# Moving half of the samples' keys to VectorE, reordering the choice of blocks, and fetching pages, output weights and mixed rows earlier

### What is the reference?

```python
def nsa_core(q, qpos, kc, vc, ks, vs, kw, vw, kpos, gates):
    s_c = einsum(q, kc) * scale                      # 127 compressed keys
    p_c = masked_softmax(s_c, cvalid)
    o_c = einsum(p_c, vc)
    p_sel = block_importance(p_c.sum(heads), ns)     # 32 blocks of 64 tokens
    cur = qpos // SEL_BLOCK                          # 64
    valid = j <= cur
    forced = valid & ((j == 0) | (j > cur - SEL_LOCAL))
    score = where(forced, inf, where(valid, p_sel, -inf))
    _, idx = top_k(score, 16)                        # SEL_TOPN
    o_s = attention over the tokens of the chosen blocks, up to qpos
    o_w = attention over the last 512 tokens
    return gates[..., 0:1] * o_c + gates[..., 1:2] * o_s + gates[..., 2:3] * o_w

# trunk_layer
out = concatenate([y_a, y_b, y_c, y_d], -1) @ w_out
x = x + ada_gate * out
```

### What does the change do?

In `stage_gather`, `("pe", 0)` and the `bias` steps move from among turns 3 to 8 to the places behind the first two eighths of the first layer; the mixed pieces move two slots back; the `stage` step stands behind turn 7, without the bias sum. SP fetches its halves of pages 4 to 7 ahead of the parameters and extra rows; ACT issues its 12 loads behind turn 3.

In `stage_choice`, `qf`, `cs` and `mx` get three buffers, normalise and turn go to s-3, values to s-4. The gate weights are fetched behind the third and fourth query tile, each with its own semaphore, and from s = 4 each step has one gate product. Query blocks 0 to 7 have at most 16 valid key blocks, so only blocks 8 to 15 sum their probabilities (`k.pg`) and are ranked; the others' bias is set to zero. The gates' sum comes behind the ranking, and with it the store of the gates.

In `stage_attention`, SP fetches the pages of samples 0, 1, 4 and 5, 16 transfers each, behind the query tiles 3, 7, 11 and 15. In the samples' attention only 2, 6, 3 and 7 are fetched. Samples 0 to 3 and the windows keep their way over PE (24 batches); the copies to `kT` go to ACT. For samples 4 to 7, DVE spreads the query over a diagonal, PE multiplies it by ones (two products of 512 columns) so that all partitions hold it, ACT copies it, and DVE multiplies and sums the keys as they lie, 4 pages at a time. PE adds the chosen blocks' bias (`bias_mm`, 16 products) and DVE one addition. SP then fetches four weight tiles and two tiles of mixed rows for `stage_output`, which has four weight buffers.

The diff, cut to its core:

```diff
-    order = [("turn", t) for t in range(4)] + [("pe", 0)] + [s for n in range(4) for s in (("turn", 4 + n), ("bias", n))] + [("stage", 0)]
+    order = [("turn", t) for t in range(8)] + [("stage", 0)]
+    SHIFT = 2
...
-            order.append(("mix", gi * 8 + n))
+            at = gi * 8 + n
+            if at < SHIFT:
+                order += [("pe", 0), ("bias", 0)] if at == 0 else [("bias", 1), ("bias", 2), ("bias", 3)]
+            else:
+                order.append(("mix", at - SHIFT))
...
         def _(sp):
+            fetch(sp, 0, NB, 2 * NB)
             for i in range(2):
...
                         raw_copy(a.copy, t).then_inc(z["rcp"], 1)
+                        if t == 3:
+                            loads()
...
+                if b in (2, 3):
+                    n = b - 2
+                    sp.dma_start(w_g[:, n], k.io["w_ada"][0].rearrange("(k p) n -> p k n", p=P)[:, :, 2 * D + n * GT:2 * D + (n + 1) * GT]).then_inc(gw_in[n], 16)
...
-            for s in range(NC + 3):
-                for step, b in ((scores, s - 1), (turn, s - 2), (values, s - 3)):
+            for s in range(NC + 4):
+                for step, b in ((scores, s - 1), (turn, s - 3), (values, s - 4)):
                     if 0 <= b < NC:
                         step(b)
-                if s == 8:
-                    pe.wait_ge(z["gw_in"], 32)
-                if 8 <= s < 8 + KT:
-                    gate(s - 8)
+                if s >= 4:
+                    gate(s - 4)
...
+                if b >= FREE:
+                    dve.wait_ge(z["probs"], b + 1)
+                    v.tensor_reduce(k.pg[:, b - FREE, 1:1 + M], c.rearrange("p h c -> p c h"), AX.X, ALU.add).then_inc(z["seen"], 1)
...
             v.tensor_scalar(e, rest[:, :, :], -2e38, NEG, ALU.is_gt, ALU.mult).then_inc(z["chosen"], 1)
+            v.memset(k.biasT[HD:HD + NBLK, 0:FREE * P], 0.0)
+            dve.wait_ge(z["gate_mm"], 1)
+            dve.wait_ge(z["gb_in"], 16)
+            v.tensor_tensor(gates[:, 0:GT], k.ps[0:NS + 1, 0, :], b_gate[:, 0:GT], ALU.add)
+            v.tensor_tensor(gates[:, GT:D], k.ps[0:NS + 1, 1, :], b_gate[:, GT:D], ALU.add).then_inc(z["gate_sum"], 1)
             dve.wait_ge(z["bias_tr"], 1)
...
+                if qb % 4 == 3:
+                    n = EARLY[qb // 4]
+                    landed = sem(f"early_pages{n}")
+                    for g in range(PAGES):
+                        load_page(k, sp, n, g, landed)
...
+        batches = [("sel", n, b4) for n in range(N0) for b4 in range(4)] + [("win", n, 0) for n in range(NS)]
...
         def scalar_part(act):
+            for half in range(2):
+                act.wait_ge(z["wide"], half + 1)
+                nc.scalar.copy(wide_q[:, 2 * half:2 * half + 2].rearrange("p n h d -> p (n h d)"), k.ps[:, 2, :]).then_inc(z["wide_cp"], 1)
             act.wait_ge(z["ex"], 1)
...
+            for half in range(2):
+                pe.wait_ge(z["spread"], 1)
+                if half:
+                    pe.wait_ge(z["wide_cp"], 1)
+                m.matmul(k.ps[:, 2, :], one[0:HD, :], spread_q[:, 2 * half:2 * half + 2].rearrange("k n h d -> k (n h d)"),
+                         start=True, stop=True).then_inc(z["wide"], 1)
             pe.wait_ge(z["cp0"], 2)
...
+            for g in range(PAGES):
+                last = m.matmul(B4[:, :, g, :], kT[HD:HD + NBLK, g * P:(g + 1) * P], qT[HD:HD + NBLK, N0:NS, :], start=True, stop=True)
+            last.then_inc(z["bias_mm"], 1)
...
+            for i in range(ND):
+                n = N0 + i
+                wait_pages(dve, n)
+                for b4 in range(4):
+                    tile, c = prods[:, b4 % 2], 4 * i + b4
...
+                    link(v.tensor_tensor(tile, at.rearrange("p g (o d) -> p g o d", o=1).broadcast_to([P, 4, H, HD]),
+                                         wide_q[:, i].rearrange("p (o h) d -> p o h d", o=1).broadcast_to([P, 4, H, HD]), ALU.mult))
+                    link(v.tensor_reduce(part[:, i, 4 * b4:4 * b4 + 4, :], tile, AX.X, ALU.add))
...
             fetch(sp, 0)
+            for i in range(NWO):
+                load_w_out(k, sp, i, sem(f"w_out_in{i}"))
+            for t in range(2):
+                load_y(k, sp, t, sem(f"first_y{t}"))
```

More of the change, by code:

```diff
@@ L1255, in stage_gather, with fetch @@
         bank_a, bank_b = k.ps[:, 0, :], k.ps[:, 7, :]
-        def fetch(eng, half):
-            for u in range(NB, 4 * NS):
+        def fetch(eng, half, first, upto):
+            for u in range(first, upto):
                 eng.wait_ge(z["ktr"], u - NB + 1)
@@ L1834, in _ @@
                     stage()
+                elif step == ("bias", 3):
+                    bias_sum()
                 elif step[0] == "second":
@@ L1957, in _ @@
             act.wait_ge(z["va_done"], 1)
-            for s in range(NC + 3):
-                for step, b in ((exps, s - 1), (probs, s - 2), (share, s - 3)):
+            for s in range(NC + 4):
+                for step, b in ((exps, s - 1), (probs, s - 3), (share, s - 4)):
                     if 0 <= b < NC:
@@ L1992, in normalise @@
-                link(v.tensor_reduce(pg[:, b, 1:1 + M], c.rearrange("p h c -> p c h"), AX.X, ALU.add))
-            for s in range(NC + 3):
-                for step, b in ((normalise, s - 2), (mask, s - 1)):
+                if b >= FREE:
+                    dve.wait_ge(z["probs"], b + 1)
+                    v.tensor_reduce(k.pg[:, b - FREE, 1:1 + M], c.rearrange("p h c -> p c h"), AX.X, ALU.add).then_inc(z["seen"], 1)
+            for s in range(NC + 4):
+                for step, b in ((normalise, s - 3), (mask, s - 1)):
@@ L2420, in pool_values @@
             def pool_values(b, G, v):
+                if b == 0:
+                    for n in range(N0, NS):
+                        wait_pages(pe, n)
                 pe.wait_ge(z["exd2"], b + 1)
@@ L2480, in _ @@
             last.then_inc(z["cp0"], 1)
+            dve.wait_ge(z["cp0"], 1)
+            for n in range(ND):
+                last = v.tensor_tensor(spread_q[:, n], k.ident[0:HD, 0:HD].rearrange("k (o d) -> k o d", o=1).broadcast_to([HD, H, HD]),
+                                       qT[0:HD, N0 + n, :].rearrange("k (h o) -> k h o", o=1).broadcast_to([HD, H, HD]), ALU.mult)
+            last.then_inc(z["spread"], 1)
             v.tensor_copy(newT[:, :, :].rearrange("d i n -> d (i n)"), k.ps[0:HD, 6, Q:2 * Q]).then_inc(z["cp0"], 1)
```

266 lines of the change are left out of this document (150 added, 116 removed).

### Where does the old version spend its time?

How to read it: one execution, slowest core, us unless ns; L and a number is a source line. 1 busy time by engine, 2 the same in 40 slices (tenths; PEclk the granted TensorE clock), 3 DMA queues, 4 the chain that set the end, 5 groups by cost and what they waited for, 6 DMA issues and landing times. The chain is left out here.

```text
span 2119.4 us, 24335 instructions
## 1 busy us (share of the span) xinstructions
PE 1888.1 (89%) x8663; PEld 1347.0 (64%) x8663; DVE 1066.8 (50%) x2180; ACT 617.2 (29%) x1112; POOL 148.8 (7%) x256
## 2 busy tenths in 40 slices
PE   6699999999999999929996848899999977877999
PEld 1588878877877787626556533444454457775886
DVE  1377538755864685435465665555555322213332
ACT  3324443434343432214212512233333310002110
POOL 2101110000000000022300000000000021000000
PEclk9799999999999999958996757999999965557999
DMA  7537555545454644326213000000000032005431
GB/s 242 181 119 235 181 193 203 183 144 185 159 196 168 195 167 156 119 83 180 75 45 98 24 21 16 10 11 11 5 11 1 0 111 76 18 13 192 137 131 57
DMA packets 139671, 230.60 MB, mean 109 GB/s; under 512 B 14439, under 2 KB 91913, under 8 KB 139080
## 3 DMA queue, kind: packets, MB, share of 16 engines
q1 hardware_dynamic: 110677, 158.88, 23.5%
q0 software_dynamic: 17296, 56.70, 7.4%
q10 hardware_dynamic: 11579, 13.48, 2.0%
HBM read 175.27 MB, written 56.15 MB: 109 GB/s over the span
## 5 line engine op out<-in xcount | busy, mean ns | idle before, releaser
L613 PE MATMUL ps<-h_hi,w_hi 128*128 128x512 f32 x832 | 341.6, 411 | 0.6 <-DMA w_lo<-split_weights 0.6
L615 PE MATMUL ps<-h_lo,w_hi 128*128 128x512 f32 x832 | 325.4, 391 | 0.0
L614 PE MATMUL ps<-h_hi,w_lo 128*128 128x512 f32 x832 | 325.1, 391 | 0.0
L2151 PE MATMUL ps<-pT,values 128*65 128x512 f32 x412 | 216.3, 608 | 0.0
L2213 ACT ACTIVATE pT<-ps 128x512 f32<-128x512 f32 x206 | 123.0, 597 | 294.5 <-PE ps L2138 196.2
L2293 DVE TENSOR_REDUCE part_max<-ps 128x1 f32<-128x512 f32 (+3 forms) x272 | 143.1, 557 | 123.0 <-PE ps L2166 49.1
L955 DVE SCALAR_TENSOR_TENSOR c_acc<-c_u,par,c_acc 128x512 f32<-128x512 f32 x240 | 180.2, 751 | 6.8
L613 PEld LDWEIGHTS ps<-h_hi,w_hi 128*128 128x128 f32 x832 | 157.3, 189 | 36.8 <-issue 7.3
L614 PEld LDWEIGHTS ps<-h_hi,w_lo 128*128 128x128 f32 x832 | 157.3, 189 | 36.2 <-issue 6.3
L615 PEld LDWEIGHTS ps<-h_lo,w_hi 128*128 128x128 f32 x832 | 156.7, 188 | 34.0
L1375 PE MATMUL ps<-rawT,x_in 128*128 128x254 f32 (+1 forms) x320 | 137.5, 590 | 0.0
(11 more groups left out here) (594 smaller groups left out, 3138.9 us busy)
## 6 DMA issues: line engine op xcount, KB each, us to landing
w_hi<-split_weights SPq DMA_DIRECT2D x78, 512.0 KB, 3.7
w_lo<-split_weights SPq DMA_DIRECT2D x78, 512.0 KB, 4.6
w_raw<-in_w_in SPq DMA_DIRECT2D x26, 512.0 KB, 4.5
split_weights<-w_hi POOLq DMA_DIRECT2D x26, 512.0 KB, 5.5
split_weights<-w_lo POOLq DMA_DIRECT2D x26, 512.0 KB, 6.2
x_in<-in_x_prompt SPq DMA_DIRECT2D x4, 2048.0 KB, 10.5
tm<-in_x_prompt SPq DMA_DIRECT2D x16, 512.0 KB, 4.7
out_y_prompt<-y_out SPq DMA_DIRECT2D x16, 512.0 KB, 2.9
```

The lines of the kernel that those rows point to most:

```text
L613: m.matmul(out, w_hi[:, b, kk, :], hh[:, kk, :], start=(kk == 0), stop=False)
L614: m.matmul(out, w_lo[:, b, kk, :], hh[:, kk, :], start=False, stop=False)
L615: return m.matmul(out, w_hi[:, b, kk, :], hl[:, kk, :], start=False, stop=(kk == KT - 1))
L2151: m.matmul(k.ps[0:VW, 5 + b, :], k.va[:, t, b, :], pT[:, i % NPT].rearrange("p h q -> p (h q)"), start=first, stop=end).then_inc(z["pv_don ...
```

### How long did it take before?

| | |
|---|---|
| median of three runs | 2120.39 us (2119.78 to 2123.8) |
| the profiled execution's own time | 2121.0 us |
| its span, first to last instruction | 2119.4 us |
| mean granted PE clock | 0.889 |
| busy: PE, PEld, DVE, ACT, POOL | 1888.1, 1347.0, 1066.8, 617.2, 148.8 us |
| `stage_gather` | from about 921 us |
| `stage_choice` | from about 1134 us |
| `stage_attention` | from about 1253 us |
| `stage_sample_attention` | from about 1715 us |
| `stage_output` | from about 1904 us |

### Did it help?

Faster: a run takes 2.9% less time than it did.

The changed kernel takes 2059.47 us (median of four runs, 2055.3 to 2060.81), the kernel before 2120.28 in the same runs: ratio 0.9706, 95% interval 0.9689 to 0.9724. It is faster, by 61 us where 84 were forecast. The time lies at the upper edge of the range (2060), inside it by half a microsecond and with one of the four executions (2060.81) outside, and close to the rival with the low clock (2056); the forecast's likeliest case (2036) did not come about.

The account below looks back on a forecast made before the run. Bounds were read by stage: PE work or waits for loads and pages, no full engine in the choice. Compression +3, choice -29, prompt's attention 0, samples' attention -46, output -12 gave -84: 2036 us, range 2022 to 2060.

Parts of the forecast that it names:

- the rival with the low clock: Choice: the clock stays low, so the stage gains 9 us instead of 29, total 2056; chance 0.20.
- the forecast's likeliest case: Whole kernel: 2036 us, own range 2024 to 2048; chance 0.60.
- the high clock: Choice: PE at 2.4 GHz from the second step on, PE's step 3.3 us, DVE setting the step at 3.9.
- the tail: Choice, after block 15's scores: ranking -7.3 us, transposes and copy -2.9, small additions of 0.5, 0.5 and 1.5.
- The low-clock step: Choice: PE's step at the low clock, with one gate product, takes 6.4 us.
- The low-clock branch: Choice at the low clock throughout: block 15 starts at 1221.7, only the end gains, -9 us for the stage.
- The first eighth: Compression, first layer: its first eighth (3.87 us) runs from near 940 instead of 960.57.
- The landing of the extra rows: Compression: the extra rows, issued some 8 us later, land at 947, bounds 943 to 952.
- the term of -6.4: Compression: the bias starts at 954 against 960.57, 6.4 us earlier.
- the eighth more done: Compression: one more eighth of the first layer is done before the bias, -3.9 us.
- the longer prologue: Samples' attention, before the key batches: copy, second spread product and compressed scores delay exp to 1730.3, +7.8 us.
- VectorE did not come last: Samples' attention: the rival had VectorE's half finish last, PE waiting 10 us, total 2046; chance 0.07.

Follow-up runs that it names:

- the run with three double steps: Changed kernel with two gate products in each of the first three steps that have one, then one per step: 2030.41 us (0.9569).

### Why was the prediction right, and where it was not?

**The sum.** -61 us measured, -84 forecast. Sign and range held, the range by half a microsecond, which is luck as much as judgement; the likeliest case (2024 to 2048) did not, its rival with the low clock did, and the missing 23 us go back to one step of the choice's sum. Block 15's scores were forecast 65.1 us into the stage and came at 91.0: 23.8 us of that are the steps, 2.1 a later block 4.

**Choice: the step that failed.** "PE is full from block 4 on and has one 512-column product a step; I take the high clock from the second step, as the nearer row has such products." The nearer row (1.00 at 78% busy) had two such products in a step, and its stretch had come to 1.00 with two. One in a step left the clock at 0.50 in all five profiled executions of kernels that have that spread, up to the tail; 2 of their 20 executions, without traces, were some 30 us faster. The low-clock step was priced rightly, 6.4 us (measured 6.56), and the tail nearly, -7.7 by its own terms (-9.1). For the high clock the sum had the wrong engine: it took PE at 3.3 us and let DVE set the step at 3.9, but in the run with three double steps PE is full, 10.00 of 10.00 us, and sets it, at 3.52 to 3.60. The low-clock branch (-9 for the stage) was too good as well: -5.6 was measured. What was missing is that both steps are lasting courses of one and the same loop, and that the question was not which clock the steps have but whether anything lifts it. The chance of 0.20 for the low clock looks too small: the row of before that bears on it, 87% busy at 0.50, stood in the prediction.

**Compression: +3, measured +4.7.** The number is near because two errors cancel. The first eighth was to run near 940; it started at 956.05, behind the ninth turn's page, a wait that the sum put at nothing. The landing of the extra rows was taken at 947, it was 953.70, 17.8 us after the issue (935.95), and past the bound of 952. Both ways end together: DVE is free at 960.38, PE at about the same time, and the bias starts at 960.72 instead of 954. So the term of -6.4 was -0.2, the eighth more done was right at -3.9, and the bias cost 9.5 us instead of 13.6, because a part of it ran at 1.00. These make +5.4, of the measured +4.7. Undoing the whole part gave the time back.

**Prompt's attention: 0, measured +1.8.** SP's page issues take 17 to 18 us each, as forecast. PE is busy for 426.5 us in the stage, before 425.3. DVE has one wait of 0.69 us at `q_hi<-q_raw`, which the view puts down to another load; that it was for the query tile is a reading. The thirteen kernels that have this stage as changed took 460.8 to 468.9 us for it, so +1.8 is within their scatter.

**Samples' attention: -46, measured -48.2.** Every term came within 1.6 us: the longer prologue was forecast at +7.8 us and was +6.2, the bias products at 7 (6.97), bias products and batches together at 68.9 from `osum` to the softmax (68.4). VectorE did not come last; its product and sum cost 1.22 and 1.22 us where 1.16 and 1.38 were taken. The page of the Trainium skill that was weighed ("TensorE: Matmul & The Clock Gate", Part 1: activity releases the throttle) was rightly left out of the sum. By this case's rows a full PE was not activity enough: in the batches it is busy for 35.00 of 35.00 us, and in the choice for 10.00 of 10.00, both at 0.50.

**Output: -12, measured -13.3.** The last low weights come 15.9 us after the stage's start (1856.64), forecast 16:

```profile
1866.38 1.04 ACT L2754 CAST w_out_hi<-x_in 128x1024 fp32r<-128x1024 f32 x1 [4.78 <-DMA x_in<-in_w_out]
1867.45 5.06 DVE L2792 TENSOR_TENSOR w_out_lo<-x_in,w_out_hi 128x1024 fp32r<-128x1024 f32 x4 [3.78 <-ACT w_out_hi L2754]
```

### What carries over to other kernels?

Where a loop fills PE at a granted clock of 0.50, price it at both clocks and ask what in it could lift the clock; filling gaps on PE is worth little as long as it stays low. In this loop it paid to put the long products early, two to a step at the start, and to spread the rest thinly behind them: by their places alone the same sixteen products were worth 0, 11.5, 12.9, 23.6 or 29.1 us. Before a lower clock is blamed for a longer stage, see whether the instructions in it last longer at all, and add up PE's waits: in the compression it was the waits. And follow the list that the engine obeys: a step needs its own inputs and those of every step ahead of it.

### What did the runs show of the hardware?

- One loop, two courses: 6.56 us a step at 0.50 and 3.52 to 3.60 at 1.00, with PE full in both. With three steps of four gate instructions instead of two at the start it took the fast one, by their times, in all nine executions of two kernels.
- The clock that had risen fell again in steps without any 512-column f32 product (scores at 1196.63 still 1.15 us, at 1201.09 2.07 us), and held in steps with one pair.
- Four f32 products of 254 columns (eight instructions), whose moving operand is read with a stride of eight elements, took 3.86 us at 0.50 and 3.82 at 1.00; four transposes of 128 columns took 1.09 and 0.62 us.
- Between 960 and 990 us PE is busy for 29.4 us or more in two orders of the same work, at 0.82 to 0.87 in one and 0.69 to 0.73 in the other.
- 24 batches each with two added 512-column bf16 products of zeros stayed at 0.50, PE 34.56 of 35.00 us busy.
- A load of 34 rows of 2048 f32 columns landed 17.8 us after its issue, in four column slices 14.8 us after the first of them.
